# Order and share of VectorE and Pool in splitting weight panels (hybrid SSD/GLA block with experts)

**Profiler page.** The page is one execution under the profiler, slowest core; times in us unless marked ns, Lnnn a source line. Parts: engine busy times, 40 slices in busy tenths (PEclk is TensorE's granted clock), DMA queues, the critical chain, the costliest instruction groups (busy, mean ns, idle before and its releaser), DMA issues.

```text
span 1198.9 us, 17797 instructions
## 1 busy us (share of the span) xinstructions
PE 1134.8 (95%) x7222; PEld 537.8 (45%) x7222; DVE 357.5 (30%) x852; ACT 232.9 (19%) x477; POOL 100.9 (8%) x102
## 2 busy tenths in 40 slices
PE   5989989999999999999999999999999999999996
PEld 5879868785333333333333333333333333333332
DVE  5887775854211111111111121111111111111112
ACT  4565445653000000000000000000000000000002
POOL 3233222660000000000000000000000000000000
PEclk9989999999999999999999999999999999999998
DMA  8334425868999999999999999999999999999994
GB/s 290 107 139 142 140 106 227 330 221 338 425 427 429 427 429 429 428 428 429 429 429 429 429 429 429 429 429 429 428 429 429 429 429 429 429 429 428 429 427 207
DMA packets 46200, 439.65 MB, mean 367 GB/s; under 512 B 7042, under 2 KB 7124, under 8 KB 21588
## 3 DMA queue, kind: packets, MB, share of 16 engines
q1 hardware_dynamic: 45728, 438.18, 87.9%
q0 software_dynamic: 304, 0.92, 0.2%
q10 hardware_dynamic: 132, 0.04, 0.0%
HBM read 438.08 MB, written 1.05 MB: 366 GB/s over the span
## 4 chain that ended last, share of the span: by engine, by line
PE 65%; DMA 19%; DVE 10%; ACT 4%; issue 2%; POOL 0%; ACTq 0%; SPq 0%; DVEq 0%; POOLq 0%
PE bank L931 23%; PE bank L1009 16%; DMA ring<-in_w_gate_up_dram 7%; DMA early<-in_w_gate_up_dram 7%; PE bank L647 4%; DMA last_slots<-in_w_gate_up_dram 4%; PE bank L649 4%; PE bank L648 4%; PE bank L923 4%; PE bank L947 2%; PE bank L940 2%; DVE u_tmp L1761 2%; PE bank L999 2%; PE bank L914 2%; ACT u_tmp L1277 1%
## 5 line engine op out<-in xcount | busy, mean ns | idle before, releaser
L1761 DVE TENSOR_SCALAR u_tmp<-bank 128x512 f32<-128x512 f32 x32 | 22.1, 692 | 656.8 <-PE bank L931 656.8
L931 PE MATMUL bank<-early,reg_s 128*64 128x512 f32 x832 | 186.0, 596 | 4.5 <-DMA early<-in_w_gate_up_dram 3.9
L931 PE MATMUL bank<-ring,reg_s 128*64 128x512 f32 x800 | 178.7, 596 | 3.8 <-DMA ring<-in_w_gate_up_dram 3.8
L1070 ACT ACTIVATE reg_s<-bank 128x128 f32<-128x128 f32 (+8 forms) x144 | 57.4, 421 | 353.3 <-PE bank L1009 247.6
L1277 ACT ACTIVATE u_tmp<-u_tmp 128x512 f32<-128x512 f32 x32 | 20.2, 630 | 497.4 <-DVE u_tmp L1761 497.4
L931 PEld LDWEIGHTS bank<-early,reg_s 128*64 128x64 f32 x832 | 57.1, 137 | 129.4 <-issue 117.5
L647 PE MATMUL bank<-uh,wh 128*128 128x272 f32 (+1 forms) x352 | 106.1, 301 | 8.0 <-DVE wl L1384 8.0
L931 PEld LDWEIGHTS bank<-ring,reg_s 128*64 128x64 f32 x800 | 55.4, 137 | 124.7 <-issue 117.6
L648 PE MATMUL bank<-ul,wh 128*128 128x272 f32 (+1 forms) x352 | 101.9, 289 | 0.0
L649 PE MATMUL bank<-uh,wl 128*128 128x272 f32 (+1 forms) x352 | 101.8, 289 | 0.0
L931 PE MATMUL bank<-last_slots,reg_s 128*64 128x512 f32 x416 | 93.0, 596 | 1.9 <-DMA last_slots<-in_w_gate_up_dram 1.9
(11 more groups left out here) (278 smaller groups left out, 1215.7 us busy)
## 6 DMA issues: line engine op xcount, KB each, us to landing
early<-in_w_gate_up_dram SPq DMA_DIRECT2D x52, 2048.0 KB, 29.9
ring<-in_w_gate_up_dram SPq DMA_DIRECT2D x50, 2048.0 KB, 31.4
ring<-in_w_down_dram SPq DMA_DIRECT2D x26, 2048.0 KB, 31.1
last_slots<-in_w_gate_up_dram SPq DMA_DIRECT2D x26, 2048.0 KB, 30.9
early<-in_w_down_dram SPq DMA_DIRECT2D x26, 2048.0 KB, 32.6
last_slots<-in_w_down_dram SPq DMA_DIRECT2D x12, 2048.0 KB, 33.4
ring<-in_w_in_dram SPq DMA_DIRECT2D x11, 2048.0 KB, 8.0
ring<-in_w_out_dram SPq DMA_DIRECT2D x4, 2048.0 KB, 8.3
```

The lines of the kernel that those rows point to most:

```text
L931: last = mm(bk[up][half * SLOTS:(half + 1) * SLOTS, :], xg[:, k, :], w[:, k % 2, up * D + half * 512:up * D + (half + 1) * 512], start=Fal ...
L1070: return a.activation(out, in_, ACT.Copy)
L1761: v.tensor_scalar(by_hidden_tile(gateS), hidden_rows(bk[0][:, :]), LIMIT, None, ALU.min).then_inc(clip_v, 1)
```

**Old kernel.**

| what | value |
|---|---|
| time, median of 3 | 1200.17 us |
| profiled execution: its time, its span | 1200.84 us, 1198.9 us |
| busy in the whole span: PE, DVE, ACT, POOL | 1134.8, 357.5, 232.9, 100.9 us |
| 30 to 60 us: PE, DVE, ACT, POOL busy | 27.07, 26.50, 18.01, 8.14 us |
| 60 to 90 us: PE, DVE, ACT, POOL busy | 24.14, 24.96, 19.37, 11.00 us |
| 90 to 120 us: PE, DVE, ACT, POOL busy | 30.00, 23.09, 15.14, 10.46 us |
| 150 to 180 us: PE, DVE, ACT, POOL busy | 26.10, 23.89, 14.47, 6.17 us |
| 300 to 330 us: PE busy, share of the DMA engines | 29.21 us, 1.00 |
| 30 to 300 us: PE waited for DVE's low half | 8.0 us, 6 times |
| 30 to 300 us: PE waited for DVE's decayed keys | 4.7 us, 4 times |

**Computes.**

```python
u = rms_norm(concat([meta, x]), mix_norm_w)       # 272 tokens x 1024
proj = u @ w_in                                   # z, xBC, dt, q, k, v, g, low-rank decay
y_ssd = rms_norm(ssd(conv_silu(xBC), dt) * silu(z))
y_gla = rms_norm(gla_chunked(q, k, v, log_a)) * silu(g)      # chunks of 16 tokens
h = x + concat([y_ssd, y_gla]) @ w_out
h = h + moe(rms_norm(h))                          # 32 experts, top 4, SwiGLU; 2 MB pieces of weights
out = rms_norm(h, final_norm_w)                   # all in float32
```

**Modification.** For panels of the input projection, Pool starts its half only when VectorE's half of the same panel is done. For panels 38 to 41, which are split during the steps of linear attention, VectorE subtracts the whole panel in one operation, behind both high halves, and Pool has no part.

```diff
+WHOLE = range(38, 42)
...
+def upper_halves(n):
+    return len([m for m in range(FIRST, n + 1) if m not in WHOLE])
...
         def _(pool):
...
                 pool.wait_ge(wh_a, 2 * (n - FIRST) + 2)
+                if n < NPJ:
+                    pool.wait_ge(wl_v, n - FIRST + 1)
...
             for n in range(FIRST, NPJ + 16):
-                low_half(n)
+                if n not in WHOLE:
+                    low_half(n)
...
         def _(pe):
...
-                for half, low in ((0, wl_v), (1, wl_g)):
-                    pe.wait_ge(low, m + 1)
+                for half in range(2):
+                    if half == 0 or n in WHOLE:
+                        pe.wait_ge(wl_v, m + 1)
+                    else:
+                        pe.wait_ge(wl_g, upper_halves(n))
...
         def _(dve):
...
+            def low_whole(n):
+                m, b = n - FIRST, n % SPLITS
+                dve.wait_ge(wh_a, 2 * m + 2)
+                dve.wait_ge(pj_full, n - SPLITS + 1)
+                slot = ring[:, (m // 4) % MRING, :].rearrange("p (k c) -> p k c", k=KC)
+                v.tensor_tensor(wl[:, b, :].rearrange("p (k c) -> p k c", k=KC), slot[:, :, (m % 4) * P:(m % 4 + 1) * P],
+                                wh[:, b, :].rearrange("p (k c) -> p k c", k=KC).bitcast(F32), ALU.subtract).then_inc(wl_v, 1)
...
                 for j in GLA_STEPS.get(n, ()):
                     decayed_keys(j)
...
                     if j % 4 == 3:
-                        low_half(n + 2)
+                        low_whole(n + 2)
```

More of the change, by code:

```diff
@@ L512, in _ @@
                 sp.wait_ge(wl_v, n - FIRST + 1)
-                sp.wait_ge(wl_g, n - FIRST + 1)
+                sp.wait_ge(wl_g, upper_halves(n))
                 first_fill(4 + j)
@@ L866, in _ @@
                         turn_rows(0)
-                    pe.wait_ge((wl_v, wl_g)[half], n - FIRST + 1)
+                    pe.wait_ge(*((wl_v, n - FIRST + 1), (wl_g, upper_halves(n)))[half])
                     cols, toks = slice(half * 512, (half + 1) * 512), slice(t * P, (t + 1) * P)
```

**After the run.** The edit hardly moved the run time (-0.32%).

Over 20 runs each, the changed kernel takes 1197.2 us (1196.24 to 1198.9) and the kernel before 1201.07 us (1198.08 to 1204.15). The ratio is 0.9968, with a 95% interval of 0.9961 to 0.9976: 3.9 us faster, between 2.9 and 4.7. The profiled execution of the changed kernel took 1197.28 us, with a span of 1195.3 us.

What follows compares the result with a forecast made beforehand. VectorE's chain was taken to set the projection stage's pace up to 90 us. Gains of 3.9 us, less four times 0.1 and 0.5 us, gave net 3.0 us: 1197.2 us, range 1192.8 to 1201.0.

Steps and rivals of the forecast that it cites:

- VectorE sets the pace up to 90 us, and its halves and a subtraction were held by Pool: Projection stage: TensorE waits 8.0 us for VectorE's halves; freeing operations held by Pool gains 0.98 + 1.07 + 0.74 us.
- The third early term, 0.74 us at 78.55 us: Early projection stretch: VectorE's half begun just after Pool's takes 1.42 us, alone 0.68; 0.74 us counted as gain.
- Pool's later start costs 0.5 us in all: Elsewhere Pool starts some 0.15 us later and runs into VectorE's next operation, mostly where TensorE limits; 0.5 us taken off.
- At 141 us, 1.09 us: The 128x416 product, 1.67 us before, would reach the operands before Pool and take 0.58: 1.09 us gained.
- The whole panels lose 0.1 us each: Four whole panels: VectorE waits for the second high half, so the product ends at 148.87 instead of 148.79 us.
- Slower, because Pool's half comes too late for TensorE: 13 early panels: Pool's half, now behind VectorE's, delays TensorE 0.6 us each, 7.8 us lost, giving 1204 us; slower 0.11.
- What is saved passes to the end: Projection stage: VectorE's savings should pass through, as the stream of expert weights starts only when this stage frees its buffers.

**Why the prediction was right in time and wrong in some of its terms.**

The forecast was 1197.2 us, 3.0 us net, and the median came to 1197.2 us. That the two agree to the tenth is luck: the forecast started from 1200.17 us, the median of three runs, the kernel before took 1201.07 us over 20 runs, and the gain was 3.9 us. The sum also had no term for TensorE's clock. The main cause of the gain is that Pool's half, started behind VectorE's, no longer holds up VectorE's operations with two SBUF operands. The new wait of Pool for VectorE's half alone, with all panels split in halves as before, gave the whole gain (1196.86 us, ratio 0.9965, 0.9954 to 0.9977, against 0.9968 for the change); the whole panels alone gave no difference that can be told (1200.35 us, ratio 0.9994, 0.9982 to 1.0005); the wait in the early panels (8 to 22) alone gave 2.2 us (ratio 0.9982, 0.9971 to 0.9994). With Pool's half cut to a small piece, in the old order, every held operation fell to about its own duration and the kernel gained 11 us (ratio 0.9907).

- **VectorE sets the pace up to 90 us, and its halves and a subtraction were held by Pool: right.** From the low half of panel 10 to that of panel 12 the time fell from 7.20 to 6.23 us, and from 12 to 13 from 6.75 to 5.68 us: 0.97 and 1.07 us, against 0.98 and 1.07 forecast. Of TensorE's 8.0 us of waiting for VectorE's halves, 5.4 us are left, and one wait of 3.9 us among them only fell to 3.7.
- **The third early term, 0.74 us at 78.55 us: wrong.** The half did shorten, from 1.42 to 0.68 us, but from it to the next half it is 2.81 us before and 2.78 after: VectorE now waits 0.62 us there for ScalarE. An operation that ends earlier is no gain where the next one waits for another engine; the step took the excess for a gain without looking at what the next operation waits for.
- **Pool's later start costs 0.5 us in all: the term was too small for the early part, as the collisions move.** A scan of 16x272 now takes 1.31 instead of 0.71 us and a half at 80.69 us 1.04 instead of 0.68, as Pool's half of the panel before holds up VectorE's half of the next one; from panel 13 to 14 the time rose from 3.66 to 4.06 us, from 22 to 23 from 4.78 to 5.14. A subtraction of 128x1088 went from 1.29 to 2.40 us, off the path. From panel 10 to 24 the pair gained 1.29 us against 2.8 gross. Two stretches in it, panels 14 to 16 and 18 to 19, are touched by spells of lower clock (a granted clock of 0.50 for some us) and differ between kernels of the same order; without them it took 46.97 and 46.98 us in the two kernels with the old order, and 45.71, 45.73 and 45.92 us in the three with the new one: 1.2 us gained.
- **At 141 us, 1.09 us: right, of which 0.75 us is left.** The product fell from 1.67 to 0.58 us, as it enters before Pool; another product just ahead rose from 0.87 to 1.14 us. From panel 24 to the first decayed-keys product the time fell from 51.73 to 50.98 us.
- **The whole panels lose 0.1 us each: the sign was wrong, the size negligible.** Linear attention took 30.65 us before and 30.44 after, a gain of 0.05 us each. VectorE does in its own time what it used to wait for. Nor do they repair a harm of the new wait: without them the stage took 30.49 us.
- **Slower, because Pool's half comes too late for TensorE: did not happen.** TensorE waits for no low half of Pool's in the trace after; it has the first half to multiply meanwhile.
- **What is saved passes to the end: right.** The lead at the first expert was 2.80 us and at the last 2.37, of which 0.61 had been there before panel 10.

So the stretches of the stage free of such spells account for 1.2 + 0.75 + 0.2, or about 2.2 us, less than the 3.0 forecast. The medians differ by 3.9, with an interval of 2.9 to 4.7, and the rest goes along with TensorE's clock. The mean granted clock of a run was 0.993 to 0.997 in the 20 runs of the changed kernel (median 0.995) and 0.989 to 0.994 in 27 runs of the kernel before (median 0.992); within either kernel the runs with the lower clock are the slower ones, by 0.5 and 0.9 us per 0.001, so 0.003 would be 1.6 to 2.7 us, an estimate. With the new wait alone the clock was 0.994 to 0.996 (median 0.995), with the early wait alone 0.993 to 0.996 (median 0.993), with whole panels alone 0.992 to 0.996 (median 0.9935). So the higher clock comes with the new order in all panels; which of TensorE's waits it hangs on is not shown. In the pair of profiles the difference lies in the last down projection, 8.78 us at a granted clock of 0.67 for part of it, against 7.09 us at 1.00; there the profile of the kernel with the new wait alone shows the slower form too, and that of the kernel with whole panels alone the faster.

That VectorE and Pool shut each other out is stated by the Trainium skill, in "SBUF — State Buffer", section "Who interferes with whom": an instruction of VectorE with two SBUF inputs contends with one of GpSimd that reads SBUF, and the order of issue decides who waits. The trace agrees: the same 128x416 product takes 1.67 us begun just after Pool's half and 0.58 us begun 0.22 us ahead of it, and Pool's half then takes 1.50 us.

**What to carry to other kernels.**

Where VectorE and Pool share one piece of work, let the one on the critical path go first, and have its signal start the other. Then look at what stands next in VectorE's queue: an operation that is ready slips in ahead of the other engine, and the one behind it is held instead, so that a stall may only move. Count an excess as a gain only if the next operation is ready by then; otherwise another engine takes it.

**What the runs showed of the hardware.**

- A plain copy with one SBUF input is held by Pool too: 128x64 took 1.27 us beside Pool's half, 0.18 us otherwise. By the Trainium skill, "SBUF — State Buffer", section "Who interferes with whom", a copy can enter a mode that uses both ports; the trace agrees so far as that such a copy waits. A reciprocal of 16x272 took 1.84 us both in the kernel before (at 40.03 us, with Pool's half from 40.32 us on) and with Pool's half cut short; operations that read one operand from PSUM and one from SBUF kept their time as well (three of 128x271: 1.55 us beside Pool's half at 34.31 us, 1.57 us without).
- The signal from VectorE's half to Pool's start takes longer than VectorE's step to its next instruction: Pool began 0.22 us behind the product that stood next in VectorE's queue.
- The same stretch of code may take 1.0 to 1.7 us more where a spell of lower granted clock falls into it (0.67 to 0.83 of full speed over 5 or 10 us), in kernels on either side of the change. One such spell goes along with a stall of VectorE: with TensorE waiting 2.2 to 3.95 us for a low half, the clock fell to 0.50 between 62 and 74 us in all five kernels with Pool's full half; with Pool's half cut short TensorE waited 1.22 us there and the clock stayed at 1.00.
